# Stick-breaking scores with both heads' rows on the array, and new turns for the weights' loads

### What is the reference?

```python
def one_block(args):
    qblk, bidx = args
    z = jnp.einsum('bhqd,bhkd->bhqk', qblk, k, preferred_element_type=jnp.float32) * scale
    ...
    log_beta = jax.nn.log_sigmoid(z)
    log_keep = jnp.where(causal, jax.nn.log_sigmoid(-z), 0.0)
    suffix = lax.cumsum(log_keep, axis=3, reverse=True) - log_keep
    a = jnp.where(causal, jnp.exp(log_beta + suffix), 0.0)
    return jnp.einsum('bhqk,bhkd->bhqd', a.astype(v.dtype), v, ...)
```

### Which lines change?

The query tile gets a second plane: plane 0 holds head 0 with zeros on head 1's partitions, plane 1 the reverse. Each score matmul then takes all 128 partitions of keys and of its plane. GpSimd writes the zeros once; a query load is two DMAs of 64 partitions. To make room, the input tile `oa` of the output projection has one buffer where it had two, and the mask `dm` is freed after the second stage. In the second stage the assumed lengths of scores (`S`) and products (`PV`, `PX`) are larger; the loads of the output weights have a stream of their own (`wl`); the first keys and queries wait for the first stores of the projections in place of all of them, and the wait for all stands at the stage's end. In `mix_streams` the assumed lengths stay.

```diff
@@ dil_streams
-        S.append((("S", u), 0.3, [("ex", u - 2), ("qs", -1 if n is None else n)]))
+        S.append((("S", u), 0.75 if n is None else 0.35, [("ex", u - 2), ("qs", -1 if n is None else n)]))
...
-        PV.append((("PV", u), 0.42, [("mp" if u % 4 == 3 else "mk", u), ("vl", 3 * p + k)] + ([freed_by(u - 2)] if first else [])))
+        PV.append((("PV", u), 0.5, [("mp" if u % 4 == 3 else "mk", u), ("vl", 3 * p + k)] + ([freed_by(u - 2)] if first else [])))
         if not a["last"]:
-            PV.append((("PX", CROSS.index(u)), 0.15, [freed_by(u - 1)]))
+            PV.append((("PX", CROSS.index(u)), 0.2, [freed_by(u - 1)]))
...
-    early = [("S", 3 * PAIR_UNITS - 1), ("ko", 63), ("so", 7)]
-    pf.append((("pf", 0), 4.0, early))
+    early = [("S", 3 * PAIR_UNITS - 1)]
+    pf.append((("pf", 0), 4.0, early + [("ko", 7), ("so", 0)]))
     for c in range(8):
-        pf.append((("pf", 1 + c), 6.0, early[:1] + [("ws", c - 2)]))
-        ws.append((("ws", c), 3.1, [("pf", 1 + c)]))
+        wl.append((("wl", c), 6.0, early + [("ws", c - 2)]))
+        ws.append((("ws", c), 3.1, [("wl", c)]))
@@ pool_dil
             for k in range(3):
                 pool_weights(e, K, k)
+            for k in range(2):
+                for h in range(2):
+                    e.memset(K.q[k][sl(h, 64), 1 - h, :], 0.0).then_inc(K.s_qz, 1)
+            e.wait_ge(K.s_qz, 4)
@@ sp_queries
-    e.dma_start(out=K.q[n % 2][:], in_=K.q_d[n % 4, n // 4]).then_inc(K.s_q[n % 2], 16)
+    for h in range(2):
+        e.dma_start(out=K.q[n % 2][sl(h, 64), h, :], in_=K.q_d[n % 4, n // 4, sl(h, 64), :]).then_inc(K.s_q[n % 2], 16)
@@ sp_dil
-        elif n == 0:
+        elif kind == "pf":
+
             e.wait_ge(K.s_sc, 3 * PAIR_UNITS)
             for k in range(4):
-                e.wait_ge(K.s_ko[k], 16 * 16)
-            for k in range(2):
-                e.wait_ge(K.s_so[k], 16 * 4)
+                e.wait_ge(K.s_ko[k], 16 * 2)
+            e.wait_ge(K.s_so[0], 16)
...
     for k in range(2):
         e.wait_ge(K.s_odo[k], 16 * 16)
+        e.wait_ge(K.s_so[k], 16 * 4)
+    for k in range(4):
+        e.wait_ge(K.s_ko[k], 16 * 16)
@@ mix_streams
-        oa.append((("oa", t), 6.0, [("os", 4 * t + k) for k in range(4)] + [("op", 16 * t - 17)]))
+        oa.append((("oa", t), 6.0, [("os", 4 * t + k) for k in range(4)] + [("op", 16 * t - 1)]))
@@ pe_mix, scores
         for h in range(2):
-            m = e.matmul(K.banks[h][:, seen(i)], lhsT=K.kv[ch % 4][sl(h, 64), lo:lo + 255:2],
-                         rhs=K.q[seg % 2][sl(h, 64), seen(i)], start=True, stop=True)
+            m = e.matmul(K.banks[h][:, seen(i)], lhsT=K.kv[ch % 4][:, lo:lo + 255:2],
+                         rhs=K.q[seg % 2][:, h, seen(i)], start=True, stop=True)
@@ sp_mix
-            if n >= 2:
-                e.wait_ge(K.s_op, 16 * (n - 1))
-            e.dma_start(out=K.oa[n % 2][:, 0:4, :], in_=K.od_d[n]).then_inc(K.s_oa[n % 2], 16)
-            e.dma_start(out=K.oa[n % 2][:, 4:8, :], in_=K.o_d[n]).then_inc(K.s_oa[n % 2], 16)
+            if n:
+                e.wait_ge(K.s_op, 16 * n)
+            e.dma_start(out=K.oa[:, 0:4, :], in_=K.od_d[n]).then_inc(K.s_oa[n % 2], 16)
+            e.dma_start(out=K.oa[:, 4:8, :], in_=K.o_d[n]).then_inc(K.s_oa[n % 2], 16)
```

More of the change, by code:

```diff
@@ L25 @@
         "s_ones s_qs s_sc s_ex s_mk_ s_mp s_pv s_px s_vsb s_oa_ s_ob s_cp s_ad s_dl s_de s_om "
-        "s_z s_E s_cl s_mk s_u1 s_F s_G s_L s_C s_X s_A s_O s_oc "
+        "s_qz s_z s_E s_cl s_mk s_u1 s_F s_G s_L s_C s_X s_A s_O s_oc "
         "s_wd s_wo s_fnw s_gram s_dg s_rl s_rs s_op s_r s_sqf s_l2 s_r2 s_h2 s_trf s_h2t "
@@ L488, in dil_streams @@
     mp = []
-    vl, od, hl, ko, so, pf, ring, ws = ([] for _ in range(8))
+    vl, od, hl, ko, so, pf, wl, ring, ws = ([] for _ in range(9))
     for p in range(4):
@@ L532, in dil_streams @@
         so.append((("so", G), 4.0, [("oa", 6 * G + 5), ("od_", 6 * G + 5)]))
-    early = [("S", 3 * PAIR_UNITS - 1), ("ko", 63), ("so", 7)]
-    pf.append((("pf", 0), 4.0, early))
+    early = [("S", 3 * PAIR_UNITS - 1)]
+    pf.append((("pf", 0), 4.0, early + [("ko", 7), ("so", 0)]))
     for c in range(8):
-        pf.append((("pf", 1 + c), 6.0, early[:1] + [("ws", c - 2)]))
-        ws.append((("ws", c), 3.1, [("pf", 1 + c)]))
-    ring.append((("rg", 0), 2.0, early[:1]))
+        wl.append((("wl", c), 6.0, early + [("ws", c - 2)]))
+        ws.append((("ws", c), 3.1, [("wl", c)]))
+    ring.append((("rg", 0), 2.0, early))
     return {"PE": [PV, S, vs], "ACT": [a_ev, a_rec, a_out, ex, qs], "DVE": [d_ev, d_div, d_out, mk], "POOL": [ring, mp, ws],
-            "SP": [vl, od, hl, ko, so, pf]}
+            "SP": [vl, od, hl, ko, so, pf, wl]}
 DIL = Turns(dil_streams(), {"S": {6: None, 7: None}},
@@ L808, in sp_dil @@
         else:
[L809 to L812, removed]
+            e.wait_ge(K.s_sc, 3 * PAIR_UNITS)
+            if n >= 2:
+                e.wait_ge(K.s_wo, n - 1)
+            e.dma_start(out=K.xr[n % 2][:], in_=K.wout_d[sl(n, 128), :]).then_inc(K.s_wf[n % 2], 16)
     for k in range(2):
         e.wait_ge(K.s_odo[k], 16 * 16)
+        e.wait_ge(K.s_so[k], 16 * 4)
+    for k in range(4):
+        e.wait_ge(K.s_ko[k], 16 * 16)
 STEPS = [(G, p, J) for G in range(8) for p in range(4) for J in range(2 * G + 1, -1, -1)]
@@ L973, in scores @@
             e.wait_ge(K.s_kv[ch % 4], 16 * (ch // 4 + 1))
-            e.wait_ge(K.s_q[seg % 2], 16 * (seg // 2 + 1))
+            e.wait_ge(K.s_q[seg % 2], 32 * (seg // 2 + 1))
         if k:
             e.wait_ge(K.s_E, k)
+        else:
+            e.wait_ge(K.s_qz, 4)
         lo = J % 2 * 256 + par
         for h in range(2):
-            m = e.matmul(K.banks[h][:, seen(i)], lhsT=K.kv[ch % 4][sl(h, 64), lo:lo + 255:2],
-                         rhs=K.q[seg % 2][sl(h, 64), seen(i)], start=True, stop=True)
+            m = e.matmul(K.banks[h][:, seen(i)], lhsT=K.kv[ch % 4][:, lo:lo + 255:2],
+                         rhs=K.q[seg % 2][:, h, seen(i)], start=True, stop=True)
         m.then_inc(K.s_z, 1)
@@ L1017, in squares @@
             e.wait_ge(K.s_oa[t % 2], 32 * (t // 2 + 1))
-        o = K.oa[t % 2]
+        o = K.oa
         for b in range(4):
@@ L1031, in out_proj @@
         for c in range(4 * g, 4 * g + 4):
-            m = e.matmul(K.banks[MIX.bank[("op", k)]], lhsT=K.oa[t % 2][:, c, sl(b, 128)],
+            m = e.matmul(K.banks[MIX.bank[("op", k)]], lhsT=K.oa[:, c, sl(b, 128)],
                          rhs=K.Wo[:, c, sl(half, 512)], start=(c == 4 * g), stop=(c == 4 * g + 3))
@@ L1406, in build @@
     K.wcol = sb(es, "wcol_sb", [128, 8], F32)
-    K.dm = sb(es, "dm", [128, 512], BF16)
     att = ExitStack()
@@ L1412, in build @@
     K.Wsb = sbs(att, "Wsb", 3, [128, 8, 512], BF16)
+    K.dm = sb(att, "dm", [128, 512], BF16)
     with ExitStack() as t:
@@ L1447, in build @@
         K.ring = sbs(t, "ring", 3, [128, 8, 256], BF16)
-        K.q = sbs(t, "q", 2, [128, 512], BF16)
+        K.q = sbs(t, "q", 2, [128, 2, 512], BF16)
         K.kv = sbs(t, "kv", 4, [128, 1024], BF16)
@@ L1461, in build @@
         K.ss2 = sb(t, "ss2", [128, 12], F32)
-        K.oa = sbs(t, "oa", 2, [128, 8, 512], BF16)
+        K.oa = sb(t, "oa", [128, 8, 512], BF16)
         K.ost = sbs(t, "ost", 2, [128, 512], BF16)
```

### Where does the old version spend its time?

How to read it: one execution, slowest core, us unless ns; L and a number is a source line. 1 busy time by engine, 2 the same in 40 slices (tenths; PEclk the granted TensorE clock), 3 DMA queues, 4 the chain that set the end, 5 groups by cost and what they waited for, 6 DMA issues and landing times.

```text
span 2554.5 us, 47651 instructions; the slowest of 8 cores (2535.0 to 2554.5 us)
## 1 busy us (share of the span) xinstructions
PE 2298.1 (90%) x13424; PEld 954.7 (37%) x13424; DVE 1945.8 (76%) x2854; ACT 1991.8 (78%) x2749; POOL 374.6 (15%) x355
## 2 busy tenths in 40 slices
PE   5888599999657889999899989998999999999999
PEld 2444245544412333333233323333333333333444
DVE  4888566865878778988888888888888887888432
ACT  4666478887667779799889887998899789899262
POOL 3567312212600000000000000000000000000010
PEclk9999799999658989999999999999999999999999
DMA  8851223334323976456426642764365376355473
GB/s 190 205 136 56 89 86 123 93 108 104 108 83 119 175 153 127 130 123 134 108 94 130 137 91 83 132 133 112 99 113 104 115 157 113 91 114 106 141 139 84
DMA packets 142587, 302.60 MB, mean 118 GB/s; under 512 B 32640, under 2 KB 71680, under 8 KB 140288
## 3 DMA queue, kind: packets, MB, share of 16 engines
q0 software_dynamic: 34432, 104.35, 25.4%
q1 hardware_dynamic: 107904, 195.21, 23.9%
HBM read 336.73 MB, written 67.11 MB: 158 GB/s over the span
## 4 chain that ended last, share of the span: by engine, by line
PE 66%; DVE 9%; issue 8%; DMA 7%; ACT 6%; POOL 2%; DVEq 0%; ACTq 0%; SPq 0%; another core or an unknown queue 0%; POOLq 0%
PE pb L1054 20%; PE pb L1068 12%; PE pb L979 6%; PE pb L1008 5%; PE pb L623 5%; PE pb L994 4%; PE pb L992 4%; PE pb L1032 3%; PE pb L560 2%; PE pb L602 2%; POOL t L399 1%; DMA W<-w_in 1%; PE pb L248 1%; DMA oa<-osb 1%; DVE P L704 1%
## 5 line engine op out<-in xcount | busy, mean ns | idle before, releaser
L1054 PE MATMUL pb<-h2T,ring 128*128 128x512 bf16 x2816 | 676.6, 381 | 15.2 <-DMA ring<-wgu 9.8
L1100 ACT ACTIVATE E<-pb 128x1024 bf16<-128x1024 f32 (+1 forms) x576 | 561.9, 975 | 102.4 <-PE pb L979 81.8
L1054 PEld LDWEIGHTS pb<-h2T,ring 128*128 128x128 bf16 x2816 | 252.4, 98 | 356.4 <-issue 96.1
L1214 DVE TENSOR_TENSOR E<-E,X 128x2048 bf16<-128x2048 bf16 x256 | 312.8, 1222 | 56.6 <-ACT X L1111 54.8
L730 POOL DMA_DIRECT2D ring<-wgu x176 | 93.3, 530 | 1711.9 <-PE pb L1054 1698.6
L1111 ACT ACTIVATE X<-pb 128x1024 bf16<-128x1024 f32 (+1 forms) x288 | 281.3, 977 | 80.5 <-PE pb L994 76.8
L1068 PE MATMUL pb<-Wd,actT 128*128 128x512 bf16 x1408 | 335.7, 382 | 6.6 <-DVE actT L1263 6.6
L1105 ACT ACTIVATE sp<-sp 128x1024 bf16<-128x1024 bf16 (+1 forms) x288 | 291.0, 1014 | 6.6 <-DVE sp L1204 5.6
L979 PE MATMUL pb<-q,kv 64*128 64x512 bf16 (+1 forms) x1152 | 224.9, 386 | 38.8 <-ACT E L1100 31.0
L1177 DVE TENSOR_SCALAR E<-E 128x2048 bf16<-128x2048 bf16 (+1 forms) x288 | 190.0, 660 | 48.5 <-ACT E L1100 48.0
L1204 DVE TENSOR_TENSOR sp<-E 128x1024 bf16<-128x1024 bf16 (+1 forms) x288 | 190.4, 661 | 46.4 <-DVE E L1197 34.1
(11 more groups left out here) (100 smaller groups left out, 3300.7 us busy)
## 6 DMA issues: line engine op xcount, KB each, us to landing
ring<-wgu POOLq DMA_DIRECT2D x176, 512.0 KB, 6.0
kv<-kv SPq DMA_DIRECT2D x144, 256.0 KB, 3.1
xs<-x SPq DMA_DIRECT2D x32, 512.0 KB, 6.4
xr<-x SPq DMA_DIRECT2D x32, 512.0 KB, 4.3
x<-xr SPq DMA_DIRECT2D x32, 512.0 KB, 2.9
xy<-x SPq DMA_DIRECT2D x32, 512.0 KB, 3.8
out<-xy SPq DMA_DIRECT2D x32, 512.0 KB, 2.9
hT_d<-hT SPq DMA_DIRECT2D x8, 1024.0 KB, 5.9
```

What stands on the lines that cost most here:

```text
L1054: m = e.matmul(K.banks[MIX.bank[(kind, n)]], lhsT=K.ring[n % 3][:, c, sl(1 if up else 0, 128)], rhs=K.h2T[t % 2][:, c, :], start=(c == 0), ...
L1100: e.activation(out=K.E[i % 4][:, par, :, seen(i)], in_=K.pb[0][:].rearrange("p (h t) -> p h t", h=2)[:, :, seen(i)], func=AF.Exp).then_inc ...
L1214: a = e.tensor_tensor(out=ei[:].rearrange("p r h t -> p r (h t)"), in0=ei[:].rearrange("p r h t -> p r (h t)"), in1=K.X[n % 2][:].rearrang ...
```

### How long did it take before?

| | before |
|---|---|
| median of 3 runs | 2556.75 us (2553.54 to 2557.96) |
| the profiled execution | 2556.07 us, span 2554.5 us |
| TensorE matmul busy | 2298.1 us, 90% |
| ScalarE busy | 1991.8 us, 78% |
| VectorE busy | 1945.8 us, 76% |
| GpSimd busy | 374.6 us, 15% |
| share of the chain that ended last | TensorE 66%, VectorE 9%, issue 8%, DMA 7%, ScalarE 6% |

### Faster or slower?

The kernel now needs 0.80% more time.

The changed kernel took 2575.29 us (median of 4 runs) beside 2556.06 us of the kernel before (4 runs): ratio 1.0080, 95% interval 1.0064 to 1.0095. It is slower by about 20 us.

A forecast was written before the change was run, and what follows sets the result against it. It took TensorE as the limit in the third stage and as 97% busy in the second stage's middle, with an idle tail; 2556.75 + 16 - 22 gave about 2551 us, range 2528 to 2573.

The forecast's parts named there:

- The score pairs: Third stage: full-array pairs cost 0.11 us more next to value products, the same between full neighbours; about +16 us in sum.
- the forecast had 19: Third stage, pairs' slots before idle time: +25 us next to value products, -6 us from the 64 half-length pairs.
- the forecast gave 3 us to that: Third stage: some of the pairs' added time falls into TensorE's idle time, leaving about +16 us.
- The second stage: Second stage: projections dealt out later fill the idle tail, output weights scaled earlier, -20 us; shorter boundary, -2 us.
- the stage's end be 2 us shorter: Boundary from second to third stage: it gets shorter, -2 us.
- One buffer for oa should cost nothing: Input tile of the output projection: one buffer in place of two adds no time.
- The strongest way to the other side: Second stage's tail VectorE-bound or ended by last stores: 5 us back, pairs cost 19, about 2570 us; slower overall 0.33.

### Why was the prediction wrong?

The prediction was 2551 us, from +16 for the score pairs in the third stage and -22 for the second stage and its end. Measured were 2575 us: about +12 and about +8.

**The main causes of the measured outcome** are two. First, in the third stage the two half-row score matmuls of a pair had run side by side, and on the whole array they run one after the other: with the 64-partition form alone put back the kernel took 2563.2 us instead of 2575.1, and with the second stage put back as well it took 2554.2, a ratio of 1.0000 to the kernel before. That is 12 of the 20 us. Second, the new order of the loads lets keys, queries and output weights for the next stage go out at about 590 to 600 us in front of the 128 KB output stores of the running stage. From a finished output to its store's landing, the longest case on a core took 19.2 us in the mean instead of 11.2: 4.9 us of it the output waited while SyncE issued the loads (0.1 before), the rest the store took to land. The output tile has two buffers, so VectorE waited for the landing, and TensorE in the end stood still for 8.7 us on the mean of the cores instead of 3.9. That is 4.8 of the 8.5 us by which the second stage grew; the other 3.7 us lie outside it and most likely come from the new order of TensorE's work (below).

**The score pairs (+16 forecast, 12 measured).** The mechanism was right: a pair in 64-row form takes one matmul's time and about 0.10 us at each border where the array's shape changes; in full form it takes two matmuls' time, 0.43 us, and costs nothing extra between full-array neighbours. Next to the value products (128*64), where one border stays in either form, the pair costs 0.10 more: in front of them its slot was 0.32 us before and 0.52 after, while the border in front of the pair (0.31 us from the matmul ahead of it, now 0.22) is gone. The size came near by luck in part. Counted over the slowest core of either kernel with the median slots of each kind of neighbour, the pairs' slots grew by some 26 us (an estimate), where the forecast had 19; and the third stage grew by 10.5 to 12 us. If the estimate is right, more than half of it fell into time that TensorE had idle, where the forecast gave 3 us to that. The Trainium skill ("TensorEngine Tiling (Array Packing)", section "Key Properties") says that a change of tiling mode drains TensorE and that different tiles work in parallel. Both agree with the traces: the 0.10 us borders, and 0.39 us for two matmuls of 512 columns that last 0.59 us in full form. So the full form saved no net time in its best place and lost some in the others.

**The second stage (-22 forecast, +8 measured).** This is the step that failed, and in two ways. The forecast took -20 us for moving projections out of the middle of the stage, where TensorE was busy 97% of 550 to 600 us, into its tail, where TensorE had some 17 of 50 us idle. This takes TensorE for the limit of the middle. The projections moved as it said: in the program's order 84 of the 96 stood ahead of the third head pair's last score before, and 67 after. That is 17 x 8 matmuls, 17 x 1.73 = 29 us of TensorE, taken out of the middle. The middle should have become 29 us shorter if TensorE had set its pace. It became 8.7 us shorter on the mean of the cores: GpSimd's first loads of gate and up weights, which wait for that score, start 307.1 us into the stage before and 298.4 after (306.9 and 300.2 in the slowest cores). The rest of the stage grew by more than that, from 107.2 to 124.5 us (109.6 and 128.8 in the slowest cores), part of it the hole. That the order does this, and not the loads, is shown by the kernel with the lengths alone put back, which has the same new loads: its middle lasts 307.6 us and its rest 117.8. So the new lengths took 9.2 us off the middle and put 6.7 on the rest, though the hole got 4.8 us smaller. Apart from the hole, then, the rest took in 29 us of TensorE's work for 11.5 us of time (6.7 + 4.8), so some 17.5 us went into idle time, and there the forecast was near. The middle gave back only 9.2 us for the same work, and there it failed. In the middle of the kernel before ScalarE was busy 47 of 50 us from 400 to 450 and VectorE 46.6 of 50 from 450 to 500. TensorE's high share there was for the most part filler, work put into gaps that something else's pace leaves. That this something is ScalarE and VectorE in turn is argued from their busy shares; no run changes their work.

The other way is what the forecast counted as a gain or as free: that the output weights could be loaded and scaled earlier, and the stage's end be 2 us shorter. With the assumed lengths put back and the new order of the loads kept, the kernel took 2584.8 us; with the order of the loads put back too, 2566.9. With the old lengths the loads' new order thus cost 16 us by the ratios (1.0113 and 1.0049), 10.5 of them in the second stage, where TensorE's longest idle stretch grew by 10.6. The end did not get shorter either: from the last unit's score to the third stage's first one it was 15.6 us before and 16.7 after on the mean of the cores, and five of the 96 projections now stand behind that score, where none stood before.

**What the new lengths brought.** With the new lengths and the new loads the kernel took 2575.1 us, with the old lengths and the new loads 2584.8 (1.0080 and 1.0113; the intervals overlap a little). The second stage differs by 2.5 us (422.9 and 425.4), with a smaller hole (8.7 and 13.5). The rest, 5.1 us, is in the third stage, whose order is the same in both, and it sits in two cores: without cores 6 and 7 (1868.9 and 1869.9 us) the old lengths have 1853.4 us there. Why those two were slow stays open. A kernel with the new lengths and the old loads was not run, so what the new order would give without the hole is an estimate. Less TensorE's longest idle stretch, the second stage lasts 410.5 us before and 412.0 and 412.3 in the two kernels with the whole stage put back; it lasts 411.9 with the old lengths and the new loads, but 414.2 with the change and 415.9 with the change and the 64-partition scores. By this the new order is 2 to 5 us worse apart from the hole, where 20 us of gain were forecast. The cores of the changed kernel suggest the same: the three with holes near 6 us (5.8 to 6.3) have second stages of 418.1 to 419.6 us, the five with holes of 9.5 to 11.8 have 421.9 to 429.0.

**One buffer for oa should cost nothing.** This held: what was left of the change with both other parts put back ran at 1.0000 (0.9989 to 1.0012).

**The strongest way to the other side** named in the prediction was a tail bound by VectorE, or a stage whose end comes later, so that only 5 us come back there and the score pairs cost the full 19. It came near in its number (2570 us), by luck for the most part: the end did come 1 us later, but the score pairs cost 12 and the second stage lost 8. Neither the middle that does not shrink nor the hole in front of the tail was in it.

### What carries over to other kernels?

Before work is moved from a full stretch of TensorE to an idle one, look at the other engines of the full stretch: if one of them is nearly as busy, the stretch may shrink by far less than the work that leaves it, here by 9 us for 29 us of TensorE's work. Before a prefetch is moved earlier, look at which small stores and loads of the running stage are issued behind it and who waits for their buffers; here ten loads of 2.25 MB in front of a 128 KB store used up the slack that two output buffers gave, 5 us by the issuing queue alone and the rest by a slower landing. And two half-row matmuls that run side by side pay for their borders; the full form with zeros won only where both neighbours were full-array and the matmuls had 256 columns (0.43 us from the matmul ahead to the one behind, instead of 0.53).

### What did the runs show of the hardware?

A border between array shapes cost TensorE about 0.10 us on each side of a pair, close to half a 512-column matmul (0.215 us), so that the packing of two heads gained nothing between full-array neighbours: 0.42 with two borders, 0.43 without. In a burst, the landing time of a 128 KB store depended on what was issued ahead of it and not on its size: 16.4 and 15.9 us behind 3.75 MB of loads, 2.4 us for the next one, 18 us later, in the same core. Issuing costs time too: ten loads kept SyncE's queue from 588.74 to 595.2 us, and an output that was ready waited 5.0 us for its store to be issued. With the keys and queries moved away from there that wait fell from 6.0 to 0.2 us on the mean of the cores, while the longest landing did not get shorter (14.5 and 15.7 us).
